# Layer 2's first modulation columns as eight small slabs in layer 1's second mixer call, in place of four wide slabs around its experts

## The chip, the cores and the metric

The kernel runs on one core of a Trainium2 chip. The metric is the time of one execution on the device, in microseconds (us), as the median over several runs.

## The reference, cut to what matters

Two layers. Each makes six modulation vectors of 1024 columns from a conditioning vector, for the image stream (`c`) and the context stream (`c_ctx`); the first two, shift and scale (2048 columns), are needed before the layer's mixer, the others later.

```python
for i in range(DEPTH):                                  # DEPTH = 2
    mod = (silu_c @ w_ada[i] + b_ada[i])[:, None, :]    # w_ada[i]: 1024 x 6144, float32
    mod_c = silu_cc @ w_ada[i] + b_ada[i]
    sh1, sc1, g1, sh2, sc2, g2 = jnp.split(mod, 6, axis=-1)
    ...
    u = _layer_norm(x) * (1.0 + sc1) + sh1
    uc = _layer_norm(xc) * (1.0 + sc1c) + sh1c
    f, fc = _token_mixer(u, uc, w_in[i], ..., not last)
    x = _post_norm(DEEPNORM_ALPHA * x + g1 * f, ln1_g[i], ln1_b[i])
    ...                                                 # 64 experts, top 8 of each token
    x = _post_norm(DEEPNORM_ALPHA * x + g2 * m, ln2_g[i], ln2_b[i])
```

The modulation of layer 2 depends on nothing that layer 1 computes, only on `c`, `c_ctx` and its own weights, so the kernel is free in where it puts the work.

## The kernel before

The program is written by hand for five engines, each with its own queue in the order of the code, with semaphores between them. The code counts layers as l = 0, 1 and mixer calls as m = 0 to 3 (layer 1's context and image calls, then layer 2's context and image calls); the texts say layer 1 and 2.

**A mixer call** is a row of projections. SyncE loads the weights as slabs of 256 columns (1 MB) into a ring of four slots, each load waiting for the slot's last user (`slab`); TensorE takes them in the same order: four Fourier slabs (`four`), the time step (`dt`), ten convolution slabs (`xbc`), six gate slabs (`z`), and then the state-space part, the branches and the output. ScalarE reads each convolution slab's product first (line 1249), VectorE adds the other taps (line 1539), and TensorE transposes the results two slabs later. State products and a Fourier transform (lines 835 and 847) follow.

**The modulation** is a product with two columns only, so it is laid out the other way round: `fourth_products` takes 32 columns of the prepared conditioning vector (`csil`) as weights and streams the slab past them, in four column strips of the array by turns; slab n puts its two rows at row 2n of each strip, so that all slabs of a set add up in one bank. One copy of that bank by ScalarE and a few small products (`fold`) turn it into a value per partition; VectorE's `modulate` adds the bias and writes `modc`, the 48 modulation columns. Columns 0 to 15 are shift and scale.

These first 16 columns of a layer are made of four wide slabs of 512 columns (2 MB each), loaded by `modulation`. For layer 2, two of the loads are issued in layer 1's expert stage just before its loop, and two after the loop, once all up products are done. TensorE multiplies all four after the loop, ahead of `sum_results`. GpSimd's loads of the results wait for the third and fourth product, because these slabs lie where the results go. The other 32 columns of a layer are 16 small slabs in the weight ring, one behind each projection slab of calls 0 and 3 (`LATE_CALLS`, `late_ada`).

**The expert loop** runs in steps of three experts: a pair, each with half a tile of tokens, and one alone. SyncE loads 3 MB for each expert into one of three slots (lines 578 and 581), each part when TensorE is through with the slot's last one. TensorE's products are at lines 1098 (pair up), 962 (alone up), 1127 and 974 (down). All engines step through 32 possible steps and skip those beyond the count, 25 in layer 1. Then GpSimd loads each tile's results in two halves (line 2097), TensorE sums six of eight ranks with gate diagonals (`sum_results`, line 646), and VectorE adds the rest, applies the norm, and after the two context tiles goes on to `first_modulations(1)` and the norms for call 2.

Of the kernel before, what the change touches and what calls it, by code (L numbers as in the profile page):

```python
# [11 lines left out]
P = 128  # L12
D = 1024
KD = D // P
# [88 lines left out]
ADA_WIDE = {0: 4, 1: 4}  # L103
ADA_LATE = 16
ADA_RING = {0: 4, 1: 4}
LATE_CALLS = (0, 3)
AHEAD = 3
# [68 lines left out]
def hybrid_block_kernel(nc, ins, consts, dfts, grid, out, scratch):  # L176
    ctx = ExitStack()
    with ctx:
# [112 lines left out]
        wide_at = {0: [ada_at + b * AW for b in range(4)], 1: [u2T_at, ln2_at, 6 * D, 12 * D]}  # L291
        wide = {l: [arena[:, o:o + AW].rearrange("p (k n) -> p k n", n=ADA_W) for o in wide_at[l]] for l in range(DEPTH)}
        part_at = {0: ada_at + 4 * AW, 1: xTe_at + 2 * D}
        wide_part = {l: arena[:, part_at[l]:part_at[l] + ADA_W] for l in range(DEPTH)}
# [45 lines left out]
        s_modc = sem("modulation_ready")  # L340
        s_slab_in = [sem(f"slab_in{i}") for i in range(NSLOT)]
# [80 lines left out]
        def wide_no(l, j):  # L422
            return j + (ADA_WIDE[0] if l else 0)

        @block.sync
        def _(sp):
# [33 lines left out]
            def modulation(l, j):  # L460
                wsrc = ins["w_ada"][l].rearrange("(p k) n -> p k n", k=KD)
                r = ADA_RING[l]
                if j >= r:
                    sp.wait_ge(s_ada_mm, wide_no(l, j - r) + 1)
                sp.dma_start(wide[l][j % r], wsrc[:, :, j * ADA_W:(j + 1) * ADA_W]).then_inc(s_ada[j % r], 16)

            def slab(m, kind, j):
# [5 lines left out]
                if kind == "ada":  # L473
                    c0 = ADA_WIDE[l] * ADA_W + j * SW
                    sp.dma_start(slot, ins["w_ada"][l].rearrange("(p k) n -> p k n", k=KD)[:, :, c0:c0 + SW]).then_inc(s_slab_in[n % NSLOT], 16)
                    return
# [56 lines left out]
            for l in range(DEPTH):  # L533
                if l == 0:
                    modulation(0, 0)
                    ctx_in()
                    params(0)
                    modulation(0, 1)
                    modulation(0, 2)
                    modulation(0, 3)  # L540
                else:
                    sp.wait_ge(e_comb[l - 1], 5)
# [86 lines left out]
        def _(pe):  # L629
# [20 lines left out]
            for l in range(DEPTH):  # L650
# [17 lines left out]

                for j in range(ADA_WIDE[l]):
                    r = ADA_RING[l]  # L670
                    pe.wait_ge(s_ada[j % r], 16 * (j // r + 1) + 16 * l)
                    fourth_products(bank[0], wide[l][j % r], j, ADA_WIDE[l]).then_inc(s_ada_mm, 1)
                    if j == 1:
                        pe.wait_ge(s_par, 16 * 7 * (l + 1))
                        tp(bank[7][:, 0:60], praw[0:60, 0, :], ident[0:60, 0:60])
                        tp(bank[7][:, 60:180], praw[0:120, 1, :], ident[0:120, 0:120]).then_inc(s_tp_par, 1)
                pe.wait_ge(s_ada_row, 2 * l + 1)
                fold(bank[2], wide_part[l], ADA_W // P, 2 * ADA_WIDE[l])
# [31 lines left out]
                for m, (cl, stream, full) in enumerate(CALLS):  # L710
# [53 lines left out]
                    def late_fold():  # L764
                        pe.wait_ge(s_ada_row, 2 * l + 2)
                        fold(bank[6], late_part, SW // P, 2 * ADA_LATE)

                    def late_ada(kind, j):
# [5 lines left out]
                        fourth_products(bank[3][:, 0:SW], ring[no % NSLOT], n, ADA_LATE).then_inc(s_slab, 1)  # L774
# [41 lines left out]
                    if full:  # L816
# [343 lines left out]
        def _(act):  # L1160
# [14 lines left out]
            for l in range(DEPTH):  # L1175
                for j in range(ADA_WIDE[l]):
                    if j == ADA_WIDE[l] - 1:
                        act.wait_ge(s_ada_mm, wide_no(l, j) + 1)
                        a_(wide_part[l], bank[0], ACT.Copy).then_inc(s_ada_row, 1)
                    if j == 1:  # L1180
                        act.wait_ge(s_tp_par, l + 1)
                        a_(par[:, :], bank[7][:, 0:180], ACT.Copy).then_inc(s_parc, 1)
                        link(a_(aneg[:, :], hpar[:, 48:96], ACT.Exp))
                        a_(aneg[:, :], aneg[:, :], ACT.Copy, scale=-1.0).then_inc(s_parc, 1)

                for m, (cl, stream, full) in enumerate(CALLS):
# [41 lines left out]
                    def late_copy(kind, j):  # L1228
                        if ada_after(m, kind, j) != ADA_LATE - 1:
                            return  # L1230
                        act.wait_ge(s_slab, SLAB_NO[(m, "ada", ADA_LATE - 1)] + 1)
# [906 lines left out]
```

## Time and profile before

| | |
|---|---|
| time, median of 3 runs | 2782.14 us (2781.91 to 2785.85) |
| time of the profiled execution | 2783.49 us |
| its span, first to last instruction | 2781.6 us |
| mean granted TensorE clock | 0.962 |
| busy: TensorE, VectorE, ScalarE, GpSimd | 91%, 35%, 19%, 9% |
| moved by DMA | 742.42 MB, mean 267 GB/s |
| wide slabs (2048 KB) of the modulation | 8 loads, median 14.8 us to landing |
| small slabs (1024 KB) of the modulation | 32 loads, median 7.9 us to landing |

The shares are means over stages that differ: in the mixer calls TensorE is the busy engine and the DMA engines stand at about half; in the two expert loops the DMA engines are busy throughout. A granted clock of 1.00 is 2.4 GHz, 0.50 is 1.2 GHz.

### The profile page before, as it was taken

The page shows a single profiled execution, that of the slowest core. Times are in us where ns is not written, and L with a number is a line of the kernel's source. Part 1 is how long each engine was busy: PE and PEld are TensorE (multiplying, and loading weights), DVE is VectorE, ACT ScalarE, POOL GpSimd, SP SyncE. Part 2 cuts the span into 40 slices and gives each one's busy share as a digit, 9 for nine tenths or more (in the row PEclk, how much of TensorE's full clock was granted, in tenths as well). Part 3 has the DMA queues.
Part 4 walks back from the last instruction along what each step waited for, and adds up shares of the span by engine and source line. Part 5 has one row for each costly group of instructions (what it writes and reads, how often), then busy time and mean ns, then how long its engine had stood idle before and what let it go on. Part 6 is the DMA issues. An engine that isn't in the chain of part 4 may idle for free. (4 is left out here: it accounts for less than half of the span.)

```text
span 2781.6 us, 34816 instructions
## 1 busy us (share of the span) xinstructions
PE 2529.3 (91%) x11180; PEld 1595.5 (57%) x11180; DVE 963.5 (35%) x2263; ACT 527.9 (19%) x1174; POOL 238.7 (9%) x394
## 2 busy tenths in 40 slices
PE   5999999999988899899999889999996898999994
PEld 3878888787864343333443367878884343343441
DVE  1436624548165111111111475445616211111114
ACT  1124411334131111111111012124311111111100
POOL 0000000000000111211111100000000111121110
PEclk8999999999999999999999989999998899999997
DMA  8864444444426999999999743764451899999983
GB/s 289 260 204 153 148 148 139 137 152 148 140 95 244 398 414 406 407 400 410 411 407 400 312 156 124 256 206 141 143 167 56 361 396 390 390 399 389 387 350 141
DMA packets 293118, 742.42 MB, mean 267 GB/s; under 512 B 33176, under 2 KB 208416, under 8 KB 238240
## 3 DMA queue, kind: packets, MB, share of 16 engines
q1 hardware_dynamic: 264672, 665.61, 64.0%
q0 software_dynamic: 28352, 75.56, 7.0%
q8 instruction: 60, 0.98, 0.1%
q14 instruction: 34, 0.28, 0.0%
HBM read 734.62 MB, written 52.58 MB: 283 GB/s over the span
## 5 line engine op out<-in xcount | busy, mean ns | idle before, releaser
L733 PE MATMUL psum<-arena 128*128 128x256 f32 x1984 | 447.7, 385 | 6.9 <-ACT arena L1193 4.1
L1098 PE MATMUL psum<-arena 128*64 128x512 f32 x1472 | 361.2, 635 | 90.0 <-DMA arena<-in_w 88.2
L733 PEld LDWEIGHTS psum<-arena 128*128 128x128 f32 x1984 | 379.4, 193 | 66.4 <-issue 7.6
L962 PE MATMUL psum<-arena 128*128 128x512 f32 x832 | 374.1, 594 | 0.0
L1985 DVE COPY arena<-psum 128x512 f32<-128x512 f32 x92 | 63.6, 692 | 614.4 <-PE psum L974 310.3
L1098 PEld LDWEIGHTS psum<-arena 128*64 128x64 f32 x1472 | 112.5, 145 | 271.9 <-issue 263.7
L1409 ACT ACTIVATE arena<-psum 128x512 f32<-128x512 f32 x92 | 54.9, 597 | 1058.3 <-PE psum L974 595.6
L744 PE MATMUL psum<-arena 128*128 128x256 f32 (+1 forms) x1088 | 237.2, 376 | 5.0 <-ACT arena L1193 5.0
L962 PEld LDWEIGHTS psum<-arena 128*128 128x128 f32 x832 | 151.6, 191 | 154.0 <-issue 154.0
L744 PEld LDWEIGHTS psum<-arena 128*128 128x128 f32 x1088 | 203.0, 198 | 38.9 <-ACT arena L1193 5.2
L974 PE MATMUL psum<-arena 128*128 128x512 f32 x416 | 198.5, 621 | 12.9 <-DVE arena L1790 9.7
L1539 DVE SCALAR_TENSOR_TENSOR grow<-psum,par,grow 128x255 f32<-128x255 f32 (+1 forms) x304 | 136.1, 479 | 139.2 <-ACT grow L1249 133.6
L889 PE MATMUL psum<-arena 128*128 128x256 f32 x768 | 173.2, 379 | 0.0
L2081 POOL DMA_INDIRECT results<-arena,ids x92 | 93.1, 1012 | 923.6 <-DVE arena L1985 923.6
L1127 PE MATMUL psum<-arena 128*64 128x512 f32 x736 | 168.1, 598 | 0.0
L1982 DVE COPY arena<-psum 128x256 f32<-128x256 f32 x92 | 39.0, 424 | 371.8 <-PE psum L969 371.8
L889 PEld LDWEIGHTS psum<-arena 128*128 128x128 f32 x768 | 144.1, 190 | 23.1
L974 PEld LDWEIGHTS psum<-arena 128*128 128x128 f32 x416 | 77.3, 196 | 128.2 <-issue 115.9
L1084 PEld LDWEIGHTS psum<-cst,arena 128*128 128x128 f32 x736 | 92.5, 192 | 67.9 <-issue 67.1
L2035 POOL MEMSET arena<- 128x1024 f32 x4 | 3.7, 950 | 1355.5 <-DVE arena L1781 1355.5
L1127 PEld LDWEIGHTS psum<-arena 128*64 128x64 f32 x736 | 48.7, 136 | 113.7 <-issue 113.7
L1084 PE MATMUL psum<-cst,arena 128*128 128x128 f32 x736 | 102.5, 283 | 7.1 <-DVEq L1956 4.5
(305 smaller groups left out, 2396.0 us busy)
## 6 DMA issues: line engine op xcount, KB each, us to landing
arena<-in_w SPq DMA_DIRECT2D x414, 1024.0 KB, 13.3
arena<-in_w_in SPq DMA_DIRECT2D x92, 1024.0 KB, 5.2
arena<-in_w_ada SPq DMA_DIRECT2D x32, 1024.0 KB, 7.9
arena<-results POOLq DMA_DIRECT2D x12, 2048.0 KB, 9.6
arena<-in_w_br_ssm SPq DMA_DIRECT2D x24, 768.0 KB, 4.4
arena<-in_w_ada SPq DMA_DIRECT2D x8, 2048.0 KB, 14.8
arena<-cumulated SPq DMA_DIRECT2D x36, 384.0 KB, 4.2
arena<-in_w_br_four SPq DMA_DIRECT2D x12, 1024.0 KB, 5.2
```

Source lines behind the costliest of these rows:

```text
L733: last = mm(o[:, a, :], w[:, k, a * P:(a + 1) * P], rhs[:, k, :], start=k == 0, stop=k == ks - 1, skip_group_check=True)
L744: last = mm(o[:, a, 0:cols], lhs[:, k, a * P:(a + 1) * P], w[:, k, 0:cols], start=k == 0, stop=k == KD - 1, skip_group_check=True)
L889: last = mm(o[:, a, :], w[:, k, a * P:(a + 1) * P], rhs[:, k, :], start=k == 0, stop=k == KD - 1, skip_group_check=True)
L962: last = mm(o.rearrange("p (a n) -> p a n", a=2), lhs(k), w[:, k, :, :], start=k == 0, stop=k == KD - 1)
L974: last = mm(bank[5 + half][:, :], src[:, k, :], w[:, k, half * 512:(half + 1) * 512], start=k == 0, stop=k == 1)
L1084: last = tp(psum[:, 2 + k // 4, (k % 4) * P:(k % 4 + 1) * P], xg[b].rearrange("p (q k) -> p k q", k=KD)[:, k, :], ident)
L1098: last = mm(bank[0][c, :].rearrange("p (a n) -> p a n", a=2), xTe[0][:, k, c], w13[b][:, k, :, :], start=k == 0, stop=k == KD - 1)
L1127: last = mm(bank[5 + half][c, :], hT[0][:, k, c], w2s[b][:, k, half * 512:(half + 1) * 512], start=k == 0, stop=k == 1)
L1409: a_(ysb[b][:, 0:512], bank[5], ACT.Copy).then_inc(z["y_act"], 1)
L1539: i_ = V.scalar_tensor_tensor(dst, src[:, a * SEQ + lo + sh:a * SEQ + hi + sh], par[:, 60 + tap * 20 + ch:61 + tap * 20 + ch], dst, ALU.mu ...
L1985: V.tensor_copy(ysb[b][:, 512:1024], bank[6]).then_inc(z["y_dve"], 1)
L2081: gp.indirect_dma_start(scratch["y"][l], bass.IndirectOffsetOnAxis(ap=ids[:, q:q + 1], axis=0), ysb[b], None, bounds_check=last_row, oob_i ...
```

## The change

Layer 2's first 16 modulation columns are no longer made from four wide slabs around layer 1's expert loop, but from eight slabs of 256 columns in the weight ring of call 1 (`NEXT_CALL`): one behind each of the four Fourier slabs and of the first four convolution slabs. ScalarE copies their bank after the last one, TensorE folds after the sixth convolution slab, and VectorE copies the folded sums, still without bias ("raw"), into `modc` columns 0 to 15 after the state pass, once call 1 has used layer 1's values there. TensorE waits for that copy before its second feature transform, which writes the same bank. `first_modulations(1)` then adds the bias in place, in one addition. The loads, the products, the fold and GpSimd's waits for wide slabs of layer 2 are gone; the transposes of layer 2's parameters stay where they were, without the slab products around them. `sum_results` waits only for the parameters, no longer for the modulation. Since slabs count in the ring, SyncE's load of the norm rows, which follows slab 12 of a call, now comes after fewer projection slabs in call 1.

The core of the diff:

```diff
@@ 
-ADA_WIDE = {0: 4, 1: 4}
+ADA_WIDE = 4
 ADA_LATE = 16
-ADA_RING = {0: 4, 1: 4}
+ADA_NEXT = 8
 LATE_CALLS = (0, 3)
+NEXT_CALL = 1
...
-    if m not in LATE_CALLS:
+    if m not in LATE_CALLS + (NEXT_CALL,):
         return None
     n = {"four": j, "xbc": 4 + j, "z": 14 + j}.get(kind, ADA_LATE)
-    return n if n < ADA_LATE else None
+    return n if n < ada_slabs(m) else None
+
+
+def ada_slabs(m):
+
+    return ADA_NEXT if m == NEXT_CALL else ADA_LATE
...
@@ SyncE
-                    c0 = ADA_WIDE[l] * ADA_W + j * SW
...
+                    c0, wl = (0, l + 1) if m == NEXT_CALL else (ADA_WIDE * ADA_W, l)
+                    c0 += j * SW
...
                 if l == 0:
-
                     params(1)
-                    modulation(1, 0)
-                    sp.wait_ge(e[l]["xt_dve"], 2)
-                    modulation(1, 1)
...
-                if l == 0:
-
-                    ups = sp.snap(n * 2 + 2)
-                    sp.wait_ge(e[l]["up"], ups)
-                    for j in range(2, ADA_WIDE[1]):
-                        modulation(1, j)
@@ TensorE
                     if i == 3:
-                        pe.wait_ge(s_modc, 3)
                         pe.wait_ge(s_parc, 3)
...
+                if l == 0:
+                    for j in range(ADA_WIDE):
+                        pe.wait_ge(s_ada[j], 16)
+                        fourth_products(bank[0], wide[j], j, ADA_WIDE).then_inc(s_ada_mm, 1)
+                        if j == 1:
+                            params_transposed()
+                    pe.wait_ge(s_ada_row, 1)
+                    fold(bank[2], wide_part, ADA_W // P, 2 * ADA_WIDE)
+                else:
+                    params_transposed()
                 if l:
                     sum_results(l - 1)
...
                         late_ada("xbc", j)
+                        if m == NEXT_CALL and j == 5:
+                            late_fold()
...
+                        if m == NEXT_CALL:
+                            pe.wait_ge(s_next, 1)
                         for g in range(1, GROUPS):
                             feature_dft(g)
@@ VectorE
-                hi = 4 * ADA_WIDE[l]
-                modulate(0, hi, bank[2][:, 0:2 * hi], ADA_W // P)
+                if l == 0:
+                    dve.wait_ge(s_ada_tp, 1)
+                    modulate(0, 16, bank[2][:, 0:32], ADA_W // P)
+                else:
+                    modulate(0, 16, modc[:, 0:16, :].rearrange("p j v -> p (j v)"), 1)
...
+                    if m == NEXT_CALL:
+                        dve.wait_ge(s_ada_tp, sums_of(m))
+                        dve.wait_ge(t_uT.sem, t_uT.at(m, 2))
+                        for c in range(2):
+                            last = V.tensor_copy(modc[:, c:16:2, :], bank[6][:, 16 * c:16 * (c + 1)].rearrange("p (j v) -> p j v", v=2))
+                        last.then_inc(s_next, 1)
+                        dve.wait_ge(s_next, 1)
@@ GpSimd
-                        if l == 0 and i < 2 and i + h:
-                            gp.wait_ge(s_ada_mm, wide_no(1, 2 + i) + 1)
```

## Rows read from the trace of the kernel before

**Rows 1.** Windows, call 1: busy time and instructions by engine, PEclk, DMA share, GB/s.

```profile
454.00:530.00 76.00, 76.00 (x383) 67.30 (x382) 39.06 (x99) 20.53 (x44) 0.00 (x0) 1.00 0.52 166
```

**Rows 2.** Waits of TensorE in layer 1's expert loop: total us, times, longest.

```profile
PE psum L1098 <- DMA arena<-in_w: 52.6, 22, 9.5
```

**Rows 3.** Timeline of SyncE's issues at the start of both expert loops.

```profile
879.32 2.77 SPq L465 DMA_DIRECT2D arena<-in_w_ada  x2
891.77 1.35 SPq L578 DMA_DIRECT2D arena<-in_w  x3
...
2181.68 2.81 SPq L578 DMA_DIRECT2D arena<-in_w  x4
```

**Rows 4.** Timeline of TensorE at the hand-over and at the end (in brackets: idle before).

```profile
1556.25 5.34 PE L659 MATMUL psum<-arena,csil 128*32 128x512 f32 x32 [4.20 <-issue]
...
1561.97 3.64 PE L659 MATMUL psum<-arena,csil 128*32 128x512 f32 x32
1566.33 1.06 PE L666 MATMUL psum<-cst,arena 128*128 128x8 f32 x8 [0.72 <-ACT arena L1179]
1568.25 20.84 PE L646 MATMUL psum<-arena 128*128 128x512 f32 x48 [0.87 <-DMA arena<-results]
...
2742.90 23.69 PE L646 MATMUL psum<-arena 128*128 128x512 f32 x48 [19.56 <-DMA arena<-results]
```

**Rows 5.** Timeline of ScalarE, first convolution slabs of calls 0 and 1.

```profile
92.94 1.02 ACT L1249 ACTIVATE grow<-psum,par 128x256 f32<-128x256 f32 x2 [5.86 <-PE psum L733]
101.04 1.02 ACT L1249 ACTIVATE grow<-psum,par 128x256 f32<-128x256 f32 x2 [7.08 <-PE psum L733]
...
464.91 1.02 ACT L1249 ACTIVATE grow<-psum,par 128x256 f32<-128x256 f32 x2 [5.79 <-PE psum L733]
471.82 1.02 ACT L1249 ACTIVATE grow<-psum,par 128x256 f32<-128x256 f32 x2 [5.89 <-PE psum L733]
```

**Rows 6.** Windows, layer 1's loop start and layer 2's end; columns as in rows 1.

```profile
911.00:914.00 3.00, 0.00 (x0) 0.00 (x0) 0.00 (x0) 0.00 (x0) 0.00 (x0) 0.50 1.00 415
2742.00:2745.00 3.00, 2.10 (x3) 1.10 (x4) 0.00 (x0) 0.00 (x0) 0.54 (x1) 0.50 1.01 431
```

**Rows 7.** Groups by line, call 0, 15 small slabs: busy, mean ns, idle before.

```profile
L659 PE MATMUL psum<-arena,csil 128*32 128x256 f32 x240 | 16.1, 385 | 0.0
...
L666 PE MATMUL psum<-cst,arena 128*128 128x32 f32 x4 | 0.5, 255 | 0.0
```

**Rows 8.** Timeline of VectorE in call 1 and at the hand-over.

```profile
458.00 0.26 DVE L1509 TENSOR_TENSOR arena<-psum,hpar 128x96 f32<-128x96 f32 x1 [17.86 <-PE psum L744]
...
591.68 0.17 DVE L1668 COPY arena<-psum 128x4 f32<-128x4 f32 x1 [26.86 <-PE psum L847]
...
1573.09 2.61 DVE L1998 SCALAR_TENSOR_TENSOR arena<-arena 128x1024 f32<-128x1024 f32 x2 [6.03 <-DMA arena<-results]
1578.90 1.29 DVE L2002 TENSOR_TENSOR arena<-arena,psum 128x512 f32<-128x512 f32 x2 [3.20 <-PE psum L646]
...
1601.07 0.38 DVE L1461 TENSOR_TENSOR modc<-psum,par 128x8 f32<-128x8 f32 x4
```

**Rows 9.** Timeline of TensorE, pair products of both loops: steps 1 and 8.

```profile
914.34 6.00 PE L1098 MATMUL psum<-arena 128*64 128x512 f32 x16 [9.50 <-DMA arena<-in_w]
...
1099.91 3.65 PE L1098 MATMUL psum<-arena 128*64 128x512 f32 x16 [1.40 <-DMA arena<-in_w]
...
2195.73 3.65 PE L1098 MATMUL psum<-arena 128*64 128x512 f32 x16 [1.38 <-DMA arena<-in_w]
...
2383.25 5.35 PE L1098 MATMUL psum<-arena 128*64 128x512 f32 x16 [3.78 <-DMA arena<-in_w]
```

**Rows 10.** Timeline of GpSimd's loads of results, layer 1 and layer 2.

```profile
1560.48 0.57 POOL L2097 DMA_DIRECT2D arena<-results  x1 [5.84 <-issue]
1564.22 0.56 POOL L2097 DMA_DIRECT2D arena<-results  x1 [3.17 <-PE psum L659]
...
2734.91 1.13 POOL L2097 DMA_DIRECT2D arena<-results  x2 [8.98 <-issue]
```

More of the change, by code:

```diff
@@ L290, in hybrid_block_kernel @@
         diag = [arena[:, xg_at + i * ON_PE * P:xg_at + (i + 1) * ON_PE * P].rearrange("p (j q) -> p j q", j=ON_PE) for i in range(4)]
[L291 to L294, printed above, removed]
+        wide = [arena[:, ada_at + b * AW:ada_at + (b + 1) * AW].rearrange("p (k n) -> p k n", n=ADA_W) for b in range(ADA_WIDE)]
+        wide_part = arena[:, ada_at + ADA_WIDE * AW:ada_at + ADA_WIDE * AW + ADA_W]
         rw = carve(KD * NE).rearrange("p (k e) -> p k e", k=KD)
@@ L340, in hybrid_block_kernel @@
         s_modc = sem("modulation_ready")
+        s_next = sem("next_modulation_copied")
         s_slab_in = [sem(f"slab_in{i}") for i in range(NSLOT)]
@@ L419, in hybrid_block_kernel, with sums_of @@
         block = ctx.enter_context(nc.Block())
-        def wide_no(l, j):
-            return j + (ADA_WIDE[0] if l else 0)
+        def sums_of(m):
+            return 2 + (LATE_CALLS[0], NEXT_CALL, LATE_CALLS[1]).index(m)
         @block.sync
@@ L458, in params, with modulation @@
                     sp.dma_start(hpar[:, o:o + n], src.to_broadcast([P, n])).then_inc(s_par, 16)
[L460 to L465, printed above, removed]
+            def modulation(j):
+                wsrc = ins["w_ada"][0].rearrange("(p k) n -> p k n", k=KD)
+                sp.dma_start(wide[j], wsrc[:, :, j * ADA_W:(j + 1) * ADA_W]).then_inc(s_ada[j], 16)
             def slab(m, kind, j):
@@ L473, in slab @@
                 if kind == "ada":
-                    c0 = ADA_WIDE[l] * ADA_W + j * SW
-                    sp.dma_start(slot, ins["w_ada"][l].rearrange("(p k) n -> p k n", k=KD)[:, :, c0:c0 + SW]).then_inc(s_slab_in[n % NSLOT], 16)
+                    c0, wl = (0, l + 1) if m == NEXT_CALL else (ADA_WIDE * ADA_W, l)
+                    c0 += j * SW
+                    sp.dma_start(slot, ins["w_ada"][wl].rearrange("(p k) n -> p k n", k=KD)[:, :, c0:c0 + SW]).then_inc(s_slab_in[n % NSLOT], 16)
                     return
@@ L534, in _ @@
                 if l == 0:
-                    modulation(0, 0)
+                    modulation(0)
                     ctx_in()
                     params(0)
-                    modulation(0, 1)
-                    modulation(0, 2)
-                    modulation(0, 3)
+                    modulation(1)
+                    modulation(2)
+                    modulation(3)
                 else:
@@ L667, in fold, with params_transposed @@
                     i_.then_inc(s_ada_tp, 1)
[L669 to L678, printed above, removed]
+                def params_transposed():
+                    pe.wait_ge(s_par, 16 * 7 * (l + 1))
+                    tp(bank[7][:, 0:60], praw[0:60, 0, :], ident[0:60, 0:60])
+                    tp(bank[7][:, 60:180], praw[0:120, 1, :], ident[0:120, 0:120]).then_inc(s_tp_par, 1)
+                if l == 0:
[8 more added lines that the diff above has]
+                    params_transposed()
                 if l:
@@ L764, in late_fold @@
                     def late_fold():
-                        pe.wait_ge(s_ada_row, 2 * l + 2)
-                        fold(bank[6], late_part, SW // P, 2 * ADA_LATE)
+                        pe.wait_ge(s_ada_row, sums_of(m))
+                        fold(bank[6], late_part, SW // P, 2 * ada_slabs(m))
                     def late_ada(kind, j):
@@ L773, in late_ada @@
                         pe.wait_ge(s_slab_in[no % NSLOT], 16 * (no // NSLOT + 1))
-                        fourth_products(bank[3][:, 0:SW], ring[no % NSLOT], n, ADA_LATE).then_inc(s_slab, 1)
+                        fourth_products(bank[3][:, 0:SW], ring[no % NSLOT], n, ada_slabs(m)).then_inc(s_slab, 1)
                     if full:
@@ L1175, in _ @@
             for l in range(DEPTH):
[L1176 to L1184, printed above, removed]
+                act.wait_ge(s_tp_par, l + 1)
+                a_(par[:, :], bank[7][:, 0:180], ACT.Copy).then_inc(s_parc, 1)
+                link(a_(aneg[:, :], hpar[:, 48:96], ACT.Exp))
+                a_(aneg[:, :], aneg[:, :], ACT.Copy, scale=-1.0).then_inc(s_parc, 1)
+                if l == 0:
+                    act.wait_ge(s_ada_mm, ADA_WIDE)
+                    a_(wide_part, bank[0], ACT.Copy).then_inc(s_ada_row, 1)
                 for m, (cl, stream, full) in enumerate(CALLS):
@@ L1228, in late_copy @@
                     def late_copy(kind, j):
-                        if ada_after(m, kind, j) != ADA_LATE - 1:
+                        if ada_after(m, kind, j) != ada_slabs(m) - 1:
                             return
-                        act.wait_ge(s_slab, SLAB_NO[(m, "ada", ADA_LATE - 1)] + 1)
+                        act.wait_ge(s_slab, SLAB_NO[(m, "ada", ada_slabs(m) - 1)] + 1)
                         a_(late_part, bank[3][:, 0:SW], ACT.Copy).then_inc(s_ada_row, 1)
@@ L1478, in first_modulations @@
                 dve.wait_ge(s_parc, 2 * l + 2)
-                dve.wait_ge(s_ada_tp, 2 * l + 1)
-                hi = 4 * ADA_WIDE[l]
-                modulate(0, hi, bank[2][:, 0:2 * hi], ADA_W // P)
+                if l == 0:
+                    dve.wait_ge(s_ada_tp, 1)
+                    modulate(0, 16, bank[2][:, 0:32], ADA_W // P)
+                else:
+                    modulate(0, 16, modc[:, 0:16, :].rearrange("p j v -> p (j v)"), 1)
                 dve.wait_ge(s_modc, 2 * l + 1)
@@ L1592, in _ @@
                     state_pass(rounds, 0)
+                    if m == NEXT_CALL:
[5 more added lines that the diff above has]
+                        dve.wait_ge(s_next, 1)
                     if m in LATE_CALLS:
-                        dve.wait_ge(s_ada_tp, 2 * l + 2)
+                        dve.wait_ge(s_ada_tp, sums_of(m))
                         modulate(16, 48, bank[6][:, 0:4 * ADA_LATE], SW // P)
```

## The prediction

> **What bounds the kernel now.** I read the profile in this order: the page's slices, to see which stages keep TensorE busy and which keep the DMA engines busy; then the windows of layer 1's second mixer call, where the work goes, and the waits and timelines of layer 1's expert loop and of the hand-over to layer 2, which it leaves. (The code counts layers and calls from 0; here layer 1 is the first layer, call 1 its second mixer call, call 0 its first.)
>
> Call 1 is bound by TensorE: over 76 us of its projections the engine is busy for all 76.00 us at a granted clock of 1.00, while the DMA engines are at 0.52 [rows 1]. A matmul added here is paid in full; a megabyte added here is not.
>
> The expert loop is the reverse. From step 1 on TensorE waits for weights 22 times, 52.6 us in all, and the longest of these, 9.5 us, is the first [rows 2]. Two wide slabs of 2 MB have just been issued in front of the weights that it waits for [rows 3]. The other waits average (52.6 - 9.5) / 21 = 2.1 us.
>
> The hand-over is bound by neither. TensorE is through with the last slabs and the fold 0.87 us before the first results land, and starts their sum at 1568.25 because they land then [rows 4].
>
> **The change, part by part.**
>
> *Added to call 1: eight slabs.* The same work stands in call 0, one slab behind each projection slab, with the same ring of four. There two convolution slabs follow each other after 101.04 - 92.94 = 8.10 us; in call 1, with no such slab, after 471.82 - 464.91 = 6.91 [rows 5]. So a slab costs 1.19 us and eight cost 9.5. The ring keeps up: a pair of slabs is 2 MB in 8.1 us, some 260 GB/s, against 415 in a full stretch [rows 6], and call 0's idle time ahead of these products is 0.0 [rows 7]. The product itself is busy for 16.1 / 15 = 1.07 us [rows 7]; the other 0.12 lies at the change from one kind of product to the other and back. The pace is the nearer price, since here too each slab stands alone among projections; 8 x 1.07 = 8.6 is the lower bound. The Trainium skill (TensorEngine Tiling (Array Packing), Key Properties) says that a change of tiling mode drains the engine, which speaks against spreading these 32-column products one by one among full-width ones. By that rule the 0.12 us is the price of two drains, and the sum is 9.5; by busy time alone it would be 8.6.
>
> *Added: the fold of these sums,* two products with 16 columns. Call 0's fold has two with 32 and is busy for 0.5 us [rows 7]. I take 0.5.
>
> *Added at nothing.* ScalarE copies one bank after the fourth convolution slab; it waits for about one slab product there, and it idles over 5 us in each slab [rows 5]. VectorE copies the raw sums into the modulation columns after the state pass; before the change it then idles 26.86 us until TensorE's transforms [rows 8], so TensorE's new wait for that copy is over long before TensorE comes to it. Without that cover it would be two small copies, about 0.4 us, and a wait. SyncE issues slab by slab anyway. Its wait for the free norm row comes some slabs earlier, with only ring loads behind it; VectorE has idled 17.86 us by the first work of call 1 [rows 8], so call 0's last norm is done by then.
>
> *Removed from the expert loop: the first two wide slabs.* The weights of step 1's pair are issued at 891.77 and TensorE starts on them at 914.34, 22.6 us later; layer 2's loop, with the same first steps and no slab in front, issues at 2181.68 and starts at 2195.73, 14.05 us later [rows 3, 9]. That is 8.5 us. Does the lead last? At step 8 layer 1 stands 1099.91 - 891.77 = 208.1 us after its issue and layer 2 2383.25 - 2181.68 = 201.6 after its own: 6.6 [rows 3, 9]. The mean over these eight steps is 7.1, and I take that: while TensorE waited, layer 1's DMA engines ran ahead with what was already queued, and that helps its next steps. Bounds: one slab of 2.1 MB at 415 GB/s is 5.1 us, which is left if the other was through when the weights were issued; and 9.50 - 1.38 us of waiting plus 6.00 - 3.65 us of a slow product are 10.5 us [rows 6, 9].
>
> *Removed from the hand-over: two wide slabs' loads, four slab products, the fold.* Products and fold are 5.34 + 3.64 + 1.06 us of TensorE [rows 4], but hidden behind the results, which GpSimd issues at 1560.48 after 5.84 us of going through the empty rest of its loop [rows 10]. The second half of the results no longer waits 3.17 us for a product [rows 10], but it was there at 1573.09, before its turn in the sum that ends at 1578.90 [rows 8]. So nothing is gained. What is late next is the sum itself. Without the products TensorE idles from about 1557 to 1568. Layer 2's end has this form: TensorE idles 19.56 us, the sum begins at a granted clock of 0.50 (1.2 GHz), and two tiles take 23.69 us against 20.84 here [rows 4, 6]. With both halves issued together the first is also there 2742.90 - 2734.91 = 7.99 us after the issue, against 7.77 here [rows 4, 10]. That is 2.85 + 0.22 = 3.1 us, and it is on the path, since VectorE waits for the first sum and works in series from there to the next mixer call [rows 8]. Bounds: 0, with the clock kept, and 3.1; I take 3.1, as the idle time is nearest to that of layer 2's end.
>
> *Moved: the parameter transposes,* to the same place with less in front; hidden as before. *Shortened: the first modulation of layer 2,* one addition of 32 elements in place of four of 8, which take 0.38 us [rows 8]; I take -0.2.
>
> **The sum.** 9.5 + 0.5 - 7.1 + 3.1 - 0.2 = +5.8 us. The profiled execution took 2783.49 us (its span of 2781.6 and 1.9 around it), which gives 2789.3. That execution is 1.35 us above the median of the runs shown, 2782.14; on the median it gives 2787.9, and I forecast 2788. About 0.2% (5.6 us) is the least that a measurement here tells from no change, so this stands on that edge. With the bounds of the slabs and the loop the main case runs from 8.6 + 0.5 - 10.5 + 3.1 - 0.2 = +1.5 to 9.5 + 0.5 - 5.1 + 3.1 - 0.2 = +7.8, or 2783.6 to 2789.9.
>
> **The rivals.**
>
> *All the bytes come back.* The loop is short of weights, so all four slabs, 8.4 MB at 415 GB/s or 20.2 us, are time won: -20.2 + 12.9 = -7.3, 2774.8, faster. For it: TensorE waits for weights at almost every step [rows 2]. Against it: the other two slabs are issued after the last weights, and the comparison with layer 2 shows 6.6 to 8.5 us. It decides if the loop gains over 18.5. Chance 0.08.
>
> *The lead melts.* A step takes (1099.91 - 914.34) / 7 = 26.5 us, of which TensorE waits 2.1 [rows 2, 9]; if the DMA engines have slack too, a late start is made up over 25 steps and the loop gains 0: +12.9, 2795. For it: the lead falls from 8.5 to 6.6. Against it: after the first step it shows no steady fall, and waits recur to the end. Chance 0.08.
>
> *The clock is kept in the hand-over.* The transposes just ahead keep it at 1.00; the hand-over costs 0.2 and the sum is +2.9, 2785.0. Against it: 9.50 us of idle time before step 1's product and 19.56 at the end both led to a slow product [rows 4, 9]. Chance 0.14.
>
> *The loop gains its upper bound,* 10.5: +2.4, 2784.5. For it: step 1 without the wait also avoids the slow clock. Against it: the comparison holds that effect already. Chance 0.08.
>
> The main case has the other 0.62; I put 0.42 of it above +5.6 us and 0.20 below. So slower 0.42 + 0.08 = 0.50; same 0.20 + 0.14 + 0.08 = 0.42; faster 0.08. The range 2781 to 2793 leaves out the melted lead and the full return of the bytes, 0.16, and holds the main case's bounds with the spread of the runs, which reaches 3.7 us above their median.
>
> **What would show it.** In the profile of the changed kernel: call 1's first two convolution slabs 8.1 us apart and its later stages some 10 us later; TensorE's wait ahead of step 1's pair 1 to 2 us, not 9.5, and the loop from its first pair product to its last about 7 us shorter; at the hand-over the first sum at a granted clock of 0.50 and about 3 us longer. I am wrong if the slabs make ScalarE or VectorE late in call 1 (over 8.5 us between slabs), if TensorE waits there for a slab, if the last step ends as late after the first as before, or if the sum starts less than 7.7 us after the results' issue.

## The result and the profile after

The changed kernel takes 2788.26 us (median of 20 runs, 2784.64 to 2794.12) against 2781.99 us (20 runs, 2776.83 to 2785.96) before: +6.3 us, ratio 1.0022 with a 95% interval of 1.0016 to 1.0028. It is slower, by about the forecast +5.8 us and by just over the 0.2% that the forecast named as its edge. Its profiled execution took 2787.23 us, with a span of 2785.4 us and a mean granted clock of 0.960.

The first convolution slabs of call 1, on ScalarE's timeline, with the time, duration, line and what ended the idle time before:

```profile
466.63 1.02 ACT L1249 ACTIVATE grow<-psum,par 128x256 f32<-128x256 f32 x2 [5.79 <-PE psum L731]
474.73 1.02 ACT L1249 ACTIVATE grow<-psum,par 128x256 f32<-128x256 f32 x2 [7.08 <-PE psum L731]
```

They stand 8.10 us apart, call 0's pace to the hundredth; they were 6.91 apart [rows 5].

The start of layer 1's expert loop, on SyncE's timeline and on TensorE's, and TensorE's waits in the loop (total, times, longest):

```profile
901.75 2.58 SPq L582 DMA_DIRECT2D arena<-in_w  x4
```

```profile
890.99 5.91 PE L1100 MATMUL psum<-arena 128*64 128x512 f32 x16 [0.83 <-ACT arena L1392]
...
916.08 3.65 PE L1100 MATMUL psum<-arena 128*64 128x512 f32 x16 [1.65 <-DMA arena<-in_w]
```

```profile
PE psum L1100 <- DMA arena<-in_w: 44.6, 23, 3.3
```

Step 1's pair now starts 14.3 us after its weights' issue (22.6 before, 14.05 in layer 2 [rows 3, 9]), and the longest wait is 3.3 us, not 9.5 [rows 2].

The hand-over: TensorE's timeline, GpSimd's loads of the first results, the windows around the start of the sum (columns as in [rows 1]), and VectorE's timeline:

```profile
1549.24 3.69 PE L976 MATMUL psum<-arena 128*128 128x512 f32 x8 [0.69 <-DVE arena L1991]
1558.88 0.33 PE L664 MATMUL psum<-cst,praw 60*128 60x60 f32 x1 [5.94 <-issue]
1559.14 0.46 PE L665 MATMUL psum<-cst,praw 120*128 120x120 f32 x1
1569.37 33.85 PE L639 MATMUL psum<-arena 128*128 128x512 f32 x72 [9.77 <-DMA arena<-results]
```

```profile
1561.37 1.14 POOL L2104 DMA_DIRECT2D arena<-results  x2 [5.84 <-issue]
```

```profile
1569.00:1572.00 3.00, 2.63 (x3) 1.18 (x4) 0.00 (x0) 0.00 (x0) 0.53 (x1) 0.50 0.99 426
1572.00:1575.00 3.00, 3.00 (x5) 1.31 (x4) 0.80 (x1) 0.00 (x0) 0.53 (x1) 0.53 1.00 426
1575.00:1578.00 3.00, 3.00 (x8) 1.33 (x7) 1.77 (x2) 0.00 (x0) 0.00 (x0) 1.00 0.97 415
```

```profile
1574.20 2.61 DVE L2007 SCALAR_TENSOR_TENSOR arena<-arena 128x1024 f32<-128x1024 f32 x2 [6.21 <-DMA arena<-results]
1582.72 1.29 DVE L2011 TENSOR_TENSOR arena<-arena,psum 128x512 f32<-128x512 f32 x2 [5.91 <-PE psum L639]
...
1604.90 0.19 DVE L1461 TENSOR_TENSOR modc<-modc,par 128x32 f32<-128x32 f32 x1
```

The sum begins at a granted clock of 0.50, and VectorE gets the first tile 13.35 us after its start; it was 10.65 (1568.25 to 1578.90 [rows 4, 8]).

To see where the time went, I cut each profiled execution at the same eight events. In us:

| from, to | before | after | again | no slabs | loads back |
|---|---|---|---|---|---|
| first convolution slab of call 0, of call 1 | 371.97 | 376.77 | 376.79 | 372.01 | 376.80 |
| first, last (tenth) convolution slab of call 1 | 65.24 | 70.33 | 70.33 | 65.24 | 70.32 |
| ... to the first pair product of the loop | 351.47 | 354.03 | 353.98 | 354.35 | 354.11 |
| ... to the last one | 640.28 | 633.50 | 633.95 | 632.96 | 639.54 |
| ... to the start of the sum | 46.35 | 44.88 | 46.43 | 44.71 | 44.55 |
| ... to VectorE's first addition | 10.65 | 13.35 | 12.35 | 13.64 | 12.21 |
| ... to the first pair product of layer 2's loop | 592.57 | 592.54 | 594.90 | | 594.79 |

("Again" is a second profile of the changed kernel, the last two columns are experiments below.) Each column is one execution. From before to after: slabs and fold 4.80 + 5.09 = +9.89, the next stage +2.56, the loop -6.78, the way to the sum -1.47, the sum +2.70, the rest of the hand-over and layer 2's mixer calls -0.03: +6.87 us. The first convolution slab of call 0 came 3.08 us earlier in this execution (92.94 and 89.86), which leaves +3.8 in its span. That start varies from 89.8 to 95.6 us over the kernels below, whatever is changed behind it.

Two rows weren't in the forecast: +2.56 ahead of the loop, and -1.47 behind it. The first comes again in the changed kernel's second profile; the second doesn't. It lies in the last down product of the loop, which took 3.69 us in the changed kernel's first profile. In the kernel before, and in the second profile of the changed kernel, it took 5.39, behind the same 0.69 us of idle time:

```profile
1546.66 5.39 PE L974 MATMUL psum<-arena 128*128 128x512 f32 x8 [0.69 <-DVE arena L1982]
```

```profile
1551.22 5.39 PE L976 MATMUL psum<-arena 128*128 128x512 f32 x8 [0.69 <-DVE arena L1991]
```

During it the granted clock fell to 0.50 in the second profile (1553 to 1555 us) and to 0.54 in the kernel before (1547 to 1549), and stayed at 1.00 in the first profile. The three runs below that are edits of the kernel before have 3.7 us there too. So the -1.47 belongs to the execution and not to the change. The same holds for the last row, 592.54 in one profile and 594.90 in the other. The experiments go for the terms first and then for the +2.56.

### The profile page after: what moved, and what is told of

Read it like the earlier page. It is cut to its first block and busy times, and to the rows that moved or that the text cites. A ratio compares the mean times of both kernels' runs of the same rounds, so it can differ in the third digit from the quotient of the medians.

```text
span 2785.4 us, 34938 instructions
## 1 busy us (share of the span) xinstructions
PE 2535.6 (91%) x11240; PEld 1597.5 (57%) x11240; DVE 963.5 (35%) x2262; ACT 527.6 (19%) x1174; POOL 238.7 (9%) x394
```

## The experiments

**The changed kernel again.** 

> The changed kernel as it is, as the base of the other runs on the same chip. Theory (four terms: +9.9 in call 1, -7 in the expert loop, +3 at the hand-over, -0.2): 6 us slower than before, 4 to 8.

Measured: 2789.95 us (11 runs), ratio 1.0026, 1.0014 to 1.0038. Call 1, the stage ahead of the loop, the loop and the sum repeat: 9.91, +2.51, -6.33, +1.70; the way to the sum (+0.08) and the last row (+2.33) do not. The loss is real, and so is the row that the forecast lacks.

**Without the slabs.** Eight becomes none, and the fold, the copies and the wait for them go:

```diff
-ADA_NEXT = 8
+ADA_NEXT = 0
```

> Changed kernel without the eight slabs, their fold, copies and waits: layer 2's first 16 modulation columns are not made, the old values stand in their place. Theory (a slab costs its 1.19 us of TensorE's pace in call 1, the fold 0.5): call 1 is 9.9 us shorter, and the whole is 10 us faster than the changed kernel, 4 faster than before. Rival (the measured slabs also cost a wait in ScalarE or VectorE, or a later clock loss): more than 11 us. Rival (part of it is hidden): under 8.

Measured: call 1 is back at 372.01 and 65.24 us, the loop keeps its gain (632.96), the sum is at 13.64. So slabs and fold account for the whole 9.89 us, as the theory had it, and the other two terms do not hang on them. The whole time, 2802.11 us, can't be compared: the values that are missing send the tokens of layer 2 to other experts, and its loop has 22 steps in place of 21. The next stage is at 354.35 here too, without any slab.

**Slabs in pairs.** The same eight slabs behind the second and fourth Fourier and convolution slabs, two at a time, so that TensorE changes between full-width and 32-column products half as often:

```diff
...
+    if kind in ("four", "xbc") and j < 4 and j % 2:
+        n = j - 1 + (4 if kind == "xbc" else 0)
+        return [n, n + 1]
...
```

> The changed kernel with the eight slabs in four pairs, behind the second and fourth Fourier slab and the second and fourth convolution slab of call 1, so that TensorE changes between full-width and 32-column products 8 times, not 16. Theory: the 0.1 to 0.2 us per slab over the busy time of its product is the price of the two changes; half of them gone, the way from the last call's convolution to the last convolution slab of this one is 0.5 to 0.8 us shorter than 376.8 + 70.3 us. Rival: the changes cost nothing and a slab costs its 1.19 us in other ways (the wait for a bank, the gap ahead of the next product); then the two stages stay at 447.1 us. The whole time stays within 1 us of the changed kernel by either.

Measured, on TensorE's timeline and in the windows behind it:

```profile
439.56 14.08 PE L741 MATMUL psum<-arena 128*128 128x256 f32 x64
453.57 1.93 PE L662 MATMUL psum<-arena,csil 128*32 128x256 f32 x32
455.44 4.07 PE L752 MATMUL psum<-arena 128*128 128x48 f32 x32
```

```profile
457.00:459.00 2.00, 2.00 (x19) 2.00 (x18) 0.00 (x0) 0.00 (x0) 0.00 (x0) 0.94 1.08 360
459.00:461.00 2.00, 2.00 (x7) 1.73 (x7) 0.94 (x4) 0.28 (x1) 0.00 (x0) 0.50 1.11 355
```

The way from the first to the tenth convolution slab fell from 70.33 to 69.71 us, with two pairs of changes fewer: 0.31 us for each pair of changes, against the 0.12 of the forecast. The 5.09 us that the change added to this stage hold the fold too, which stands between two convolution slabs of the changed kernel:

```profile
506.97 0.51 PE L659 MATMUL psum<-cst,arena 128*128 128x16 f32 x4
```

From the start of one slab's product to the next it is 7.75 us with the fold between them (500.06 to 507.81) and 7.34 without (507.81 to 515.15), so the fold costs 0.41. A slab then costs (5.09 - 0.41) / 4 = 1.17 us here, 0.31 for the changes and 0.86 for the work. The four Fourier slabs tell the same: from the first one's start to the time step's 31.65 us (423.79 to 455.44) against 32.32, 0.33 for each pair. The rule of the Trainium skill (TensorEngine Tiling (Array Packing), Key Properties), that a change of mode drains the engine, agrees with these two numbers. But none of it arrived: 378.08 us to call 1's first convolution slab, where 376.8 stood, so that the two stages together take 447.8 us, no less than by the rival (447.1), and 2790.08 us in all (7 runs, ratio 1.0026). The second window shows why: the clock falls to 0.50 although TensorE is busy for all of the 2.00 us, behind 32-column and 48-column products.

**Loads put back.** Two loads of 2 MB at their old place ahead of the loop, awaited after it, used by nothing; and the first of them alone:

```diff
...
                     params(1)
+                    extra(0, u2T_at)
+                    sp.wait_ge(e[l]["xt_dve"], 2)
+                    extra(1, ln2_at)
...
```

> The changed kernel with two 2 MB loads put back in front of layer 1's expert loop, at the old places in SyncE's order and into the old areas; nothing uses them except that TensorE awaits them after the loop (no computation is left out). Theory: the loop's gain of 6.3 to 6.8 us is these two loads and nothing else, so the first wait of the loop is 9 to 10 us again (2.7 in the changed kernel), the loop from first to last pair product takes 640 us again instead of 633.5 to 634.0, and the whole kernel is about 6.5 us above the changed one. Rival: the gain comes from elsewhere (the other position of the stage, the waits that are gone); then the first wait comes back but the loop stays near 634 to 636, since the lead melts.

> The changed kernel with the first alone of the two 2 MB loads put back ahead of layer 1's expert loop, awaited after the loop and otherwise unused (no computation is left out). With both back the loop takes 639.5 us from first to last pair product, without them 633.5 to 634.0. Theory: each megabyte in front of the weights costs the same, so one load costs half and the loop takes 636 to 637 us. Rival: the first load is through before the weights are issued and only the second is paid; then the loop stays at 633.5 to 634.5.

With both, TensorE's waits in the loop and its timeline at step 1:

```profile
PE psum L1110 <- DMA arena<-in_w: 47.0, 22, 6.9
```

```profile
923.02 6.08 PE L1110 MATMUL psum<-arena 128*64 128x512 f32 x16 [6.94 <-DMA arena<-in_w]
```

The loop takes 639.54 us, 5.6 to 6.0 more than without, and the whole 2795.01 us (5 runs, ratio 1.0047), 6.75 above the changed kernel's 2788.26 (timed on another chip). The first wait is 6.9 us and not 9 to 10, so that part of the expectation missed; the stage's length did not. With one load (one run, 2791.62 us) the loop takes 635.80: the first costs 1.9 to 2.3 us, the second 3.7. Neither half of the second expectation holds: the first is cheap but not free. The loads are the loop's gain. Counted from the loop's first pair product, step 1 starts 5.3 us later with both loads than without (30.39 and 25.09 us), and that isn't made up over 24 steps.

**All four wide slabs after the loop,** in the kernel before: its first two loads moved behind the up products, in front of the results:

```diff
...
-                    modulation(1, 0)
-                    sp.wait_ge(e[l]["xt_dve"], 2)
-                    modulation(1, 1)
...
-                    for j in range(2, ADA_WIDE[1]):
+                    for j in range(ADA_WIDE[1]):
...
```

> Kernel before with all four wide slabs of layer 2 loaded after the expert loop, the two that lie where the results go first; the rest as before. Theory (the loop pays 7 us for the two loads ahead of it; the place after the loop is free as long as the loads end before the results are wanted): the loop is 7 us shorter. 8.4 MB from the end of the up products take about 20 us, just to the time when the results are issued; so the results may come 0 to 3 us later, and the whole is 4 to 7 us faster than before. Rival (a transfer at the hand-over delays the results in full): 10 us later there, and 3 slower than before.

Measured: 2801.45 us (6 runs, ratio 1.0059, 1.0041 to 1.0078). The loop gains 5.6 us (634.68), but the sum starts 25.7 us later after the last pair product (72.03, 46.35 before). Both the theory (0 to 3 us later) and the rival (10) missed that. SyncE's, GpSimd's and TensorE's timelines, and a window of the wait:

```profile
1533.80 12.00 SPq L465 DMA_DIRECT2D arena<-in_w_ada  x4
```

```profile
1553.02 1.16 POOL L2094 DMA_DIRECT2D arena<-results  x2 [6.60 <-DMA results<-arena,ids]
1564.59 0.53 POOL L2094 DMA_DIRECT2D arena<-results  x1 [10.41 <-DMA arena<-results]
1570.25 0.53 POOL L2094 DMA_DIRECT2D arena<-results  x1 [5.13 <-DMA arena<-results]
```

```profile
1556.39 1.92 PE L656 MATMUL psum<-arena,csil 128*32 128x512 f32 x16 [0.93 <-DMA arena<-in_w_ada]
1581.32 3.64 PE L656 MATMUL psum<-arena,csil 128*32 128x512 f32 x16 [23.00 <-DMA arena<-in_w_ada]
```

```profile
1557.00:1581.00 24.00, 1.31 (x16) 0.13 (x4) 4.42 (x12) 0.61 (x3) 1.06 (x2) 0.63 0.92 386
```

The third slab's product starts at 1556.39, the fourth's only at 1581.32: its load, issued by 1545.80, shares the DMA engines, at 0.92 and 386 GB/s, with four loads of results that were issued after it. The sum comes behind that product and the fold. Two wide slabs behind the loop are hidden; four are not.

**TensorE kept busy ahead of the sum.** Seven constant products into a bank that the sum doesn't use yet:

```diff
                     params_transposed()
+                    for _ in range(7):
+                        mm(bank[0], ones, cst[:, 0:512], start=True, stop=True)
```

> Changed kernel with seven products of constants, 128 x 512, ahead of the sums at the hand-over; their result is read by nobody. They fill the time in which TensorE waits for the results. Theory (the hand-over lost time because TensorE came to the sum at the low clock): the first two sums take about 20.8 us, not 23.7, the first sum ends 2.7 us sooner after its start, and the whole is 2.7 us faster than the changed kernel, some 3 slower than before. Rival (the hand-over lost time because both halves of the results are loaded together): the clock rises, but the first sum ends no sooner, and the whole is as slow as the changed kernel.

TensorE's and GpSimd's timelines, and the windows (the products, and the start of the sum):

```profile
1565.38 8.76 PE L678 MATMUL psum<-cst 128*128 128x512 f32 x14
1575.22 31.51 PE L639 MATMUL psum<-arena 128*128 128x512 f32 x72 [1.08 <-DMA arena<-results]
```

```profile
1567.36 1.14 POOL L2106 DMA_DIRECT2D arena<-results  x2 [5.84 <-issue]
```

```profile
1565.00:1568.00 3.00, 3.00 (x6) 1.34 (x7) 0.00 (x0) 1.08 (x2) 0.65 (x2) 0.50 0.00 0
...
1574.00:1577.00 3.00, 1.92 (x5) 0.87 (x5) 0.00 (x0) 0.00 (x0) 0.54 (x1) 1.00 1.02 437
```

From the sum's start to VectorE's addition it is 10.64 us again, with both halves of the results still issued together. So the clock is the whole term, and the joint issue costs the sum nothing here. The whole time doesn't show it, against the expectation: 2791.47 us (8 runs, ratio 1.0025), where the changed kernel on the same chip took 2789.95; the runs of either spread over some 11 us.

**The kernel before without the four products,** its loads kept:

```diff
-                    fourth_products(bank[0], wide[l][j % r], j, ADA_WIDE[l]).then_inc(s_ada_mm, 1)
+                    if l == 0:
+                        fourth_products(bank[0], wide[l][j % r], j, ADA_WIDE[l]).then_inc(s_ada_mm, 1)
+                    else:
+                        pe.sem_inc(s_ada_mm, 1)
...
```

> The kernel before, all four wide loads and the waits on them kept, but without the four slab products, the fold and the copy of their bank for layer 2; left out is the making of layer 2's first 16 modulation columns, so its stages behind layer 1 are not compared. Theory: the products kept TensorE's clock up while it waited for the results; without them the sum of the first tile takes 12.4 to 13.4 us from its start to VectorE's addition, instead of 10.65, at a granted clock of 0.50 at its start, and everything ahead of the hand-over takes as long as before (65.24 us from the first to the last convolution slab of call 1, 351.5 to the loop, 640 in the loop). Rival: the longer sum of the changed kernel comes from the results being issued together; then this kernel, which issues them apart, stays at 10.65.

Measured: 13.45 us in the sum, and ahead of it the kernel before (372.00, 65.23, 351.59, 639.01). That is the theory's number, but the run doesn't exclude the rival: with the products gone nothing holds GpSimd back, and it issued both halves together here too:

```profile
1556.15 1.14 POOL L2103 DMA_DIRECT2D arena<-results  x2 [5.84 <-issue]
```

The run with the seven products is the one that does. (There is one run here, 2803.85 us, with 22 steps in layer 2's loop, so its whole time can't be compared either.)

**TensorE kept busy in the stage ahead of the loop.** The 2.56 us that no term explains lie at two products. The first costs 1.6 us. TensorE's timeline in the changed kernel, with the products around it, its window, and the same place in the kernel before with its own:

```profile
723.01 0.66 PE L909 MATMUL psum<-cst,arena 128*128 128x128 f32 x4 [0.38 <-ACT arena L1329]
725.07 4.44 PE L917 MATMUL psum<-arena 128*128 128x256 f32 x12 [1.40 <-ACT arena L1329]
729.35 2.75 PE L921 MATMUL psum<-arena 128*128 128x256 f32 x12
```

```profile
725.00:728.00 3.00, 2.93 (x7) 2.39 (x8) 0.00 (x0) 0.02 (x1) 0.00 (x0) 0.50 0.00 0
```

```profile
716.37 0.65 PE L907 MATMUL psum<-cst,arena 128*128 128x128 f32 x4 [0.38 <-ACT arena L1329]
718.43 2.86 PE L915 MATMUL psum<-arena 128*128 128x256 f32 x12 [1.41 <-ACT arena L1329]
```

```profile
718.00:721.00 3.00, 2.57 (x12) 2.29 (x13) 0.00 (x0) 0.38 (x2) 0.00 (x0) 1.00 0.00 0
```

The idle times ahead are the same to 0.01 us, but in the one kernel the clock falls to 0.50 and in the other it doesn't. The second is a down product at the start of the expert stage, 120 us on, in the kernel before and in the changed one:

```profile
837.51 5.22 PE L974 MATMUL psum<-arena 128*128 128x512 f32 x8 [9.04 <-DVE arena L1790]
```

```profile
846.05 6.24 PE L976 MATMUL psum<-arena 128*128 128x512 f32 x8 [9.04 <-DVE arena L1799]
```

It starts at a granted clock of 0.50 in both, behind the same 9.04 us of idle time, but in the changed kernel stays there longer: 1.0 us more. The edit goes for the first; it puts small constant products behind each group of transposes:

```diff
                                 last.then_inc(t_ytp.sem, 1)
+                                if m == 1:
+                                    for _ in range(3 if k == 5 else 1):
+                                        mm(bank[5][:, 0:192], ones, cst[:, 0:192], start=True, stop=True)
```

> The changed kernel with small constant products (128 rows, 192 columns) into a free part of a bank after each group of transposes of the normed states in call 1, three after the last group; their results are not used. The 2.5 us that the changed kernel loses between the last convolution slab of call 1 and the loop (354.0 against 351.5) lie where the granted clock falls to 0.50 behind those transposes. Theory: with the engine kept busy there the clock does not fall, the product behind takes 2.9 us as in the kernel before, not 4.4, and the stage 351.5 to 352.5 us. Rival: the fall does not hang on the idle time there; then the product stays at 4.4 us and the stage at 354 or above.

```profile
730.26 1.14 PE L913 MATMUL psum<-cst 128*128 128x192 f32 x6
731.84 2.86 PE L920 MATMUL psum<-arena 128*128 128x256 f32 x12 [0.43 <-ACT arena L1332]
```

The product takes 2.86 us and the stage 350.66, below its range; the down product of the expert stage is back at 5.24 us too. The whole is 2787.02 us (11 runs, ratio 1.0016, 1.0007 to 1.0025). In this profile, though, the clock fell at the time step of call 1 as with the slabs in pairs (378.46 us to its first convolution slab, 376.8 without), in code that this edit doesn't touch.

**The three edits together,** and then with the clock kept up in layer 2 as well: the same small products in call 3 and 18 constant ones ahead of the last sum (`m in (1, 3)`, `range(18)`).

> The changed kernel with three edits together: the slabs in pairs, seven constant products ahead of the sum of layer 1's results, and the small constant products behind the normed states' transposes of call 1. Theory (the stages add up): slabs 9.9 less 0.6 to 1.2, loop -6.5, sum 0 (10.65 us again), the stage from the last convolution slab to the loop 350.7 us, which is 0.8 below the kernel before; together 1 to 2 us above the kernel before, ratio 1.0000 to 1.0010, so the loss that was measured is gone but no gain is left. Rival: the clock falls elsewhere in exchange (in the time-step products of call 1, as in the last two runs), and the whole stays 4 us or more above the kernel before, ratio 1.0015 or more.

> The kernel of the three edits, with the same small products behind the transposes of layer 2's second call too, and 18 constant products (128x512) in the idle time of 19.5 us ahead of the last sum. Theory: the fall of the clock costs 1.8 us in layer 2's second call (4.54 against 2.75 us for the product behind) and 2.85 us in the last sum (23.7 against 20.84); both are got back, the sum from its start to VectorE's addition takes 10.6 instead of 13.5 us, and the whole is 4 to 5 us below the kernel of the three edits and 2 to 3 below the kernel before, ratio 0.9988 to 0.9995. Rival: the constant products of the end run at the low clock for long and delay the sum, or the clock falls again before it; then the last sum still takes 12.5 us or more.

The first takes 2787.13 us (12 runs, ratio 1.0018, 1.0009 to 1.0027): the rival's range. The stages that were mended are (69.70, 351.45, 10.64 us), but the clock falls again at the time step (377.86), and the way through layer 2's mixer calls takes 594.94 in place of 592.57. The second of these isn't shown to come in exchange: the changed kernel's second profile has 594.90 without any of the edits.

The second is worse, 2792.12 us (6 runs, ratio 1.0036), though the product in call 3 took 2.86 us, not 4.54, and the way through layer 2's mixer calls 591.99. TensorE's timeline at the end:

```profile
2739.74 18.23 PE L1172 MATMUL psum<-cst 128*128 128x512 f32 x36 [9.76 <-issue]
2757.81 20.76 PE L649 MATMUL psum<-arena 128*128 128x512 f32 x48
```

The last sum runs at full clock (10.57 us to the addition, 13.5 before), but the products started late, after 9.76 us of TensorE's own issue, and the sum had to wait for their end, 8.2 us after GpSimd saw the first results land (2749.65). At the hand-over the seven products ended 3.98 us ahead of the sum, and it took 13.47 us: the clock was down again.

**The kernel before with its clock kept up.** Wide slabs as before; the small products in call 3, and 8 products, not 18, ahead of the last sum.

> The kernel before (wide slabs kept), with two additions: the small constant products behind the transposes of the normed states in layer 2's second call, and 8 constant products (128x512) ahead of the last sum, where 18 ended after the results had landed and so delayed the sum. Theory: the product behind the transposes takes 2.9 us, not 4.5, and the last sum 10.6 to 11 us to VectorE's addition, not 13.5; if the two stand, the whole is 3 to 5 us below the kernel before, ratio 0.998 to 0.999, the first version below both kernels. Rival: as in the kernel of three edits, what is got back at one place is lost at another where the clock then falls, and the whole stays within 1.5 us of the kernel before, ratio 0.9995 to 1.0005.

```profile
2735.92 8.62 PE L1160 MATMUL psum<-cst 128*128 128x512 f32 x16 [9.49 <-issue]
2745.74 20.84 PE L646 MATMUL psum<-arena 128*128 128x512 f32 x48 [1.21 <-DMA arena<-results]
```

The last sum takes 10.65 us to the addition, 2.85 less than in [rows 4]. The median is 2780.69 us (11 runs) against 2785.10 (15 runs) on the same chip, ratio 0.9990, with an interval of 0.9979 to 1.0001 that still takes in no change. It is the only kernel here that isn't above the kernel before. The product in call 3 took 2.86 us in place of 4.54, but the way from the hand-over to layer 2's loop was 593.42 us, no shorter than the 592.57 before. The profiled execution as a whole took 2783.40 us, as long as the 2783.49 before, so the rival isn't excluded.

## Why the prediction was right

*Slabs and fold, +10.0.* Measured 9.89, 0.41 of it the fold (0.5 in the forecast), and shown to be theirs by the kernel without them. Only the split of a slab was off: 0.12 us was put down to the changes of kind, and the pairs show 0.31 to 0.33. The product's busy time of 1.07 us is more than the 0.86 of its work, so of the forecast's two prices the pace was the one to take, and busy time the wrong bound.

*The loop, -7.1.* Measured -6.8 and -6.3; with the loads back the gain is gone. The rivals with other sizes fall: the lead doesn't melt, the bytes don't all come back, and the gain isn't 10.5. The mean over eight steps of the comparison with layer 2's loop gave the size to within a microsecond, but that it did is in part luck, for it hangs on where the comparison stops. At step 20, in the kernel before, layer 1 and layer 2:

```profile
1416.80 3.65 PE L1098 MATMUL psum<-arena 128*64 128x512 f32 x16 [0.82 <-DMA arena<-in_w]
```

```profile
2693.24 3.65 PE L1098 MATMUL psum<-arena 128*64 128x512 f32 x16 [1.44 <-DMA arena<-in_w]
```

After their issues that is 525.03 and 511.56 us [rows 3], a gap of 13.5 and not 7.1. The later growth isn't the loads': in the changed kernel, with no slab in front of either loop, the same gap, counted from the first pair product, goes from -0.6 us at step 1 to +7.0 at step 20 (-0.4 to +5.2 in the second profile). What it comes from stays open.

*The hand-over, +3.1.* The sum took +2.7 and +1.7 us more. The mechanism is shown: busy until 1.08 us before the sum, TensorE kept its clock, and the term vanished. The rival in which the clock is kept without that does not hold. The two small transposes ahead (0.33 and 0.46 us) did not keep it. The landing's 0.22 us was met, but it is no more than its spread: from the issue of the first results to the sum it is 8.00 us (1561.37 to 1569.37), 7.84 in the second profile and 7.77 before, and between 7.66 and 8.11 over the changed kernel's variants below.

*The first modulation, -0.2.* One addition of 0.19 us in place of four, as said.

*What the sum left out* is +2.5 us ahead of the loop, two products at the low clock, in a stage that the change doesn't touch. With it the four terms make +8.2 us in the first profile and +7.6 in the second, where +5.8 was forecast and the medians differ by 6.3. So the mechanisms and sizes of the four terms were right, but that the total came out within half a microsecond is in part luck: what the clock does elsewhere, -1.47 and -0.03 us in one execution and +0.08 and +2.33 in the other, is as large as the term that was missed. That the products behind the idle times are what pays was shown; why the clock falls there was not and stays open: it does in all seven profiles of the changed kernel and its variants that leave TensorE idle there, and in none of the four of the kernel before and its variants. The kernel without slabs does the same work up to there as the kernel before, and shows the fall. The Trainium skill (TensorE: Matmul & The Clock Gate, Part 1) says that the gate's timing runs freely and is not reset when a kernel starts; the falls at the time step, in one profile and not in another of the same code, agree with that, but seven against none is more order than it would give by itself.

## What to carry to other kernels

A load off a stage that is short of bytes is paid for where it lands: here 6.5 us of DMA time were bought with 9.9 us of TensorE time, in a stage with no TensorE time to spare. Price both sides by the nearest stage of the same kernel that already has, or lacks, the same work. Compare such stages step by step, for what is made up later must be in the number, and look whether the gap levels off or goes on growing: here, what grew later had another cause. And ask of work that is taken out of a wait what it did there besides: four slab products that nobody waited for had kept the clock up for the sum that everybody waits for.

## What the runs showed of the hardware that was not expected

- The granted clock fell to 0.50 while TensorE was, by its records, busy for all of the time, behind products with 32 and 48 columns (459 to 461 us, slabs in pairs).
- 1.08 to 1.21 us without work ahead of a sum left the clock at 1.00; 3.98 us and 9.77 us left it at 0.50.
- A pair of changes between full-width and 32-column products costs 0.31 to 0.33 us.
- With the two queues both loaded, a 2 MB load issued by 1545.80 was first used at 1581.32, behind 8 MB of results issued from 1553.02 on, while the next older load was used at 1556.39.
